# Hybrid decoder layer on eight cores: order of the first loads, of the first pair's units and of the recurrence steps

### What is the reference?

```python
z = _rmsnorm(h, g_mix) @ w_in                     # columns: q, f, i, og | ga, gb
fgate = lb + (1.0 - lb) * jax.nn.sigmoid(f)       # group A: 8 heads, key and value dim 128
S_t = diag(f_t) S_{t-1} + k_t v_t^T               # k = 1 - fgate, v = i, chunks of 64 tokens
o_t = S_t^T q_t                                   # then norm, * silu(og)
u = ga * jax.nn.sigmoid(gb)                       # group B: GLU
c = depthwise_conv31(u) + conv_b                  # then group norm, silu
h = h + concat(o_a, o_b) @ w_out
h = h + (silu(hf @ w_gate) * (hf @ w_up)) @ w_down   # hf = rmsnorm(h); a last rmsnorm gives y
```

### What was edited?

On SyncE's queue, x tile 4 and all behind it are issued when the first weight slab has landed. Only the identity is loaded ahead of the x tiles, the rest of the constants behind tile 3. The first pair runs its six "of" units, then its nine "ov" units, and its decay pieces stand five or six units earlier. ScalarE's squares and scalings of the x tiles have a table of their own (XS_AT). REC_AT and SMP_AT are new tables: units 18 to 22 carry no recurrence step. In the conv fronts, TensorE now runs slot steps behind each of the two matmul groups of a front unit. The load of wrep waits for the last sample step of pair 2.

```diff
-        FIRST = [("of", 0, 0), ("ov", 0, 0), ("ov", 0, 1), ("of", 1, 0), ("ov", 0, 2), ("of", 0, 1), ("ov", 0, 3),
-                 ("of", 1, 1), ("ov", 0, 4), ("ov", 0, 5), ("of", 0, 2), ("of", 1, 2), ("ov", 0, 6), ("ov", 0, 7),
-                 ("ov", 0, 8)]
+        FIRST = [("of", m, bi) for bi in range(3) for m in range(2)] + OWN[1]
...
-        X_AT = {0: (0, 1, 2, 3), 3: (4,), 5: (5,), 8: (6,), 10: (7, 8), 15: (9,), 16: (10,), 18: (11,), 19: (12,),
-                21: (13,), 22: (14,), 23: (15,), 24: (16,), 25: (17,)}
+        X_AT = {0: (0, 1, 2, 3), 2: (4, 5), 4: (6, 7, 8)}
+        X_AT.update({u: (9 + i,) for i, u in enumerate((12, 14, 16, 18, 19, 21, 22, 24, 25))})
+        XS_AT = {0: (("sq", 2), ("sc", 1), ("sq", 3), ("sq", 4), ("sc", 3), ("sq", 5)),
+                 2: (("sq", 6), ("sc", 5), ("sq", 7)), 4: (("sq", 8), ("sc", 7)),
+                 8: (("sq", 9),), 10: (("sq", 10), ("sc", 9)), 12: (("sq", 11),), 14: (("sq", 12), ("sc", 11)),
...
-        for _i, _u in enumerate((4, 6, 9, 13, 15, 19, 22, 25, 28, 31, 34, 38)):
+        for _i, _u in enumerate((9, 12, 15, 18, 19, 21, 22, 27, 31, 33, 35, 38)):
...
-        for _s, _u in enumerate([u for u in range(2, NU) if not SMP_AT[u]]):
+        for _s, _u in enumerate((2, 3, 4, 5, 6, 7, 8, 10, 11, 13, 14, 15, 16, 17, 23, 24, 25, 26, 27, 28, 29, 31, 32, 33,
+                                 34, 35, 36, 37)):
...
-        V_AT = [{11: ("scan", 0), 12: ("sub", 0), 13: ("scan", 1), 14: ("sub", 1), 15: ("k", 0), 17: ("k", 1),
+        V_AT = [{5: ("scan", 0), 6: ("sub", 0), 7: ("scan", 1), 8: ("sub", 1), 9: ("k", 0), 11: ("k", 1),
...
-        A_AT = [{10: (("ln", 0),), 11: (("ln", 1),), 13: (("exp", 0),), 15: (("exp", 1),)}]
+        A_AT = [{4: (("ln", 0),), 5: (("ln", 1),), 7: (("exp", 0),), 9: (("exp", 1),)}]
...
             for g in range(3):
                 for bi in range(3):
-                    front_unit(g, bi)
-                    for _ in range(2):
+                    for half in range(2):
+                        front_unit(g, bi, (half,))
                         for s in REC3_AT[n3]:
                             rec_step(3, s)
...
-            e.dma_start(out=cst, in_=cst_d).then_inc(d_cst.on(by=16), 16)
+            e.dma_start(out=ident_f, in_=cst_d[:, C_ID:C_ID + 128]).then_inc(d_id.on(by=16), 16)
             for i, (r0, n) in enumerate(xtiles):
                 b, j = xbuf(i)
+                if i == 4:
+                    e.wait_ge(d_wb[0].s, d_wb[0].at(0))
...
+                if i == 3:
+                    e.dma_start(out=cst[:, C_MASK:NCST], in_=cst_d[:, C_MASK:NCST]).then_inc(d_cst.on(by=16), 16)
...
             e.wait_ge(v_dec.s, v_dec.at("q", 3, 1))
+            e.wait_ge(p_smp.s, p_smp.at("o", 2, 3))
             e.dma_start(out=wrp[0:120, :], in_=wrep_d).then_inc(d_wrep.on(by=16), 16)
```

More of the change, by code:

```diff
@@ L225, in mix @@
             return mixA[:, c, :] if c < 8 else mixB[:, c - 8, :]
-        d_vec, d_cst = sig("d_vec"), sig("d_cst")
+        d_vec, d_id, d_cst = sig("d_vec"), sig("d_id"), sig("d_cst")
         d_x = [sig("d_x%d" % i) for i in range(5)]
@@ L279, in build_nc @@
             _u = _gp * NU + (27 if _gp == 0 else 0)
-            for _o, _st in ((7, ("t", 0, 0)), (8, ("t", 0, 1)), (11, ("t", 1, 0)), (12, ("t", 1, 1)), (16, ("s", 0)),
+            for _o, _st in ((6, ("t", 0, 0)), (8, ("t", 0, 1)), (11, ("t", 1, 0)), (13, ("t", 1, 1)), (16, ("s", 0)),
                             (17, ("s", 1))):
@@ L488, in pe @@
                             smp_step(gp - 1, gi, s)
-            e.wait_ge(v_c.s, v_c.at("end"))
+            e.wait_ge(v_c.s, v_c.at("cst"))
             ring = [0]
@@ L504, in front_bank, with front_unit @@
                 return j % 3
-            def front_unit(g, bi):
+            def front_unit(g, bi, halves=(0, 1)):
                 c0, n = CBL[bi]
@@ L512, in front_unit @@
                     e.wait_ge(d_wb[(gp % 2) * 2 + 1].s, d_wb[(gp % 2) * 2 + 1].at("c", gp))
-                feat(front_bank(), wg, m, xT3, c0, n).then_inc(p_cu.on("g", g, bi), 1)
-                feat(front_bank(), wa, m, xT3, c0, n).then_inc(p_cu.on("a", g, bi), 1)
+                if 0 in halves:
+                    feat(front_bank(), wg, m, xT3, c0, n).then_inc(p_cu.on("g", g, bi), 1)
+                if 1 in halves:
+                    feat(front_bank(), wa, m, xT3, c0, n).then_inc(p_cu.on("a", g, bi), 1)
             def back_conv(g):
@@ L780, in x_sq, with x_sc @@
                              accum_out=ssb[0:n, i:i + 1]).then_inc(a_x.on("sq", i), 1)
[L782 to L793, removed]
+            def x_sc(i):
+                n = xtiles[i][1]
+                e.wait_ge(g_x.s, g_x.at("rs", i))
+                if i >= 2:
+                    e.wait_ge(p_x.s, p_x.at(i - 2, 1))
+                e.activation(out=xnb[1][0:n, :], in_=xin[xbuf(i)[0]][0:n, :], func=AF.Copy,
+                             scale=ssb[0:n, 32 + i:33 + i]).then_inc(a_x.on("xn", i), 1)
             def rec_step(gp, s):
@@ L857, in act @@
                 for u, (kind, m, bi) in enumerate(UN[gp]):
-                    for i in (X_AT.get(u, ()) if gp == 0 else ()):
-                        x_slot(i)
+                    for part, i in (XS_AT.get(u, ()) if gp == 0 else ()):
+                        (x_sq if part == "sq" else x_sc)(i)
                     e.wait_ge(p_blk.s, p_blk.at(gp, u))
@@ L944, in act @@
                 for bi in range(3):
-                    front_unit(g, bi)
-                    for _ in range(2):
+                    for half in range(2):
+                        if half == 0:
+                            front_unit(g, bi)
                         for s in REC3_AT[n3]:
@@ L1060, in dve @@
                             op=ALU.subtract).then_inc(v_c.on("ct"), 1)
-            e.wait_ge(d_cst.s, d_cst.at())
+            e.wait_ge(d_id.s, d_id.at())
             e.tensor_copy(out=identb, in_=ident_f).then_inc(v_c.on("identb"), 1)
@@ L1066, in dve @@
             e.tensor_scalar(out=cc, in0=ct, scalar1=0.25, scalar2=-0.25, op0=ALU.mult, op1=ALU.add)
-            e.tensor_copy(out=indb, in_=cst[:, C_IND:C_IND + 64])
-            e.tensor_copy(out=dmb, in_=cst[:, C_DM:C_DM + 32])
             e.tensor_scalar(out=cw4, in0=cw4, scalar1=0.5, scalar2=None, op0=ALU.mult)
@@ L1271, in dve @@
                         x_tile(i)
+                    if (gp, u) == (0, 1):
+                        e.wait_ge(d_cst.s, d_cst.at())
+                        e.tensor_copy(out=indb, in_=cst[:, C_IND:C_IND + 64])
+                        e.tensor_copy(out=dmb, in_=cst[:, C_DM:C_DM + 32]).then_inc(v_c.on("cst"), 1)
                     for st in PRE_AT[gp * NU + u]:
@@ L1326, in dve @@
                 for bi in range(3):
-                    front_unit(g, bi)
-                    for _ in range(2):
+                    for half in range(2):
+                        if half == 1:
+                            front_unit(g, bi)
                         for s in REC3_AT[n3]:
```

### Where does the old version spend its time?

How to read it: one execution, slowest core, us unless ns; L and a number is a source line. 1 busy time by engine, 2 the same in 40 slices (tenths; PEclk the granted TensorE clock), 3 DMA queues, 4 the chain that set the end, 5 groups by cost and what they waited for, 6 DMA issues and landing times.

```text
span 1857.2 us, 33938 instructions; the slowest of 8 cores (1844.8 to 1857.2 us)
## 1 busy us (share of the span) xinstructions
PE 1710.9 (92%) x13900; PEld 1208.2 (65%) x13900; DVE 471.5 (25%) x911; ACT 487.1 (26%) x903; POOL 155.8 (8%) x140
## 2 busy tenths in 40 slices
PE   1789989899877998997999999999999999999997
PEld 1557767667644554445666666666665679999986
DVE  3272544534533312342111111111111100000005
ACT  3472454545444545211100000000000000010011
POOL 2111011011031000000000000000100000000000
PEclk9989999999987999997999999999999999999998
DMA  9757245262568693731668678667596687555555
GB/s 243 143 138 105 54 71 92 58 106 62 84 139 138 118 193 77 196 136 46 61 77 91 56 82 91 60 78 87 65 130 67 79 157 146 69 64 64 66 84 185
DMA packets 257636, 188.26 MB, mean 101 GB/s; under 512 B 5179, under 2 KB 248251, under 8 KB 253167
## 3 DMA queue, kind: packets, MB, share of 16 engines
q0 software_dynamic: 193792, 102.77, 48.4%
q1 hardware_dynamic: 63693, 83.32, 14.7%
HBM read 254.20 MB, written 27.91 MB: 152 GB/s over the span
## 4 chain that ended last, share of the span: by engine, by line
PE 85%; DMA 5%; ACT 4%; DVE 3%; issue 3%; DVEq 0%; POOL 0%; another core or an unknown queue 0%; ACTq 0%; POOLq 0%; SPq 0%
PE PS L450 50%; PE PS L755 17%; PE PS L473 6%; PE PS L676 5%; DMA arena<-w_in 3%; PE PS L532 2%; DMA arena<-w_up 2%; PE PS L737 1%; PE PS L648 0%; DMA arena<-xall 0%; PE PS L337 0%; DVE arena L1206 0%; PE PS L689 0%; PE PS L700 0%; PE PS L437 0%
## 5 line engine op out<-in xcount | busy, mean ns | idle before, releaser
L450 PE MATMUL PS<-arena 128*128 128x344 bf16 (+6 forms) x6528 | 999.7, 315 | 24.8 <-DMA arena<-w_in 18.1
L450 PEld LDWEIGHTS PS<-arena 128*128 128x128 bf16 x6528 | 639.3, 99 | 361.4 <-issue 30.3
L755 PE MATMUL PS<-arena 128*128 128x256 bf16 x2816 | 311.8, 274 | 0.8 <-DVE arena L1450 0.8
L755 PEld LDWEIGHTS PS<-arena 128*128 128x128 bf16 x2816 | 276.5, 98 | 34.3 <-issue 1.2
L1450 DVE TENSOR_TENSOR arena<-PS,arena 128x352 bf16<-128x352 f32 (+1 forms) x132 | 68.5, 519 | 559.6 <-PE PS L450 559.6
L1022 ACT ACTIVATE arena<-PS 128x352 f32<-128x352 f32 (+1 forms) x132 | 60.7, 460 | 560.9 <-PE PS L450 560.9
L473 PE MATMUL PS<-arena 128*128 128x256 bf16 (+1 forms) x1152 | 140.9, 278 | 2.5 <-DMA arena<-w_in 1.8
L473 PEld LDWEIGHTS PS<-arena 128*128 128x128 bf16 (+1 forms) x1152 | 110.0, 99 | 21.5 <-issue 3.6
L676 PE MATMUL PS<-arena 128*128 128x512 bf16 x448 | 102.4, 391 | 0.5 <-ACT arena L1011 0.5
L1040 ACT ACTIVATE arena<-arena 128x256 bf16<-128x256 f32 x64 | 26.7, 417 | 281.5 <-DVE arena L1486 281.5
L1486 DVE TENSOR_TENSOR arena<-PS,arena 128x256 f32<-128x256 f32 x64 | 27.2, 425 | 272.3 <-PE PS L755 263.3
(11 more groups left out here) (185 smaller groups left out, 1037.9 us busy)
## 6 DMA issues: line engine op xcount, KB each, us to landing
arena<-w_in POOLq DMA_DIRECT2D x24, 1024.0 KB, 11.9
arena<-xall SPq DMA_DIRECT2D x24, 1024.0 KB, 7.6
arena<-w_gate POOLq DMA_DIRECT2D x22, 1024.0 KB, 15.7
arena<-w_up POOLq DMA_DIRECT2D x22, 1024.0 KB, 20.3
arena<-w_down POOLq DMA_DIRECT2D x8, 2816.0 KB, 26.4
arena<-arena SPq DMA_DIRECT2D x128, 65.8 KB, 2.5
arena<-sh SPq DMA_DIRECT2D x16, 512.0 KB, 4.8
shn<-arena SPq DMA_DIRECT2D x16, 512.0 KB, 3.2
```

The lines of the kernel that those rows point to most:

```text
L450: ins = e.matmul(ps(b)[:, 0:n], w[:, k, m * 128:(m + 1) * 128], src3[:, k, c0:c0 + n], start=(k == 0), stop=(k == 15))
L755: ins = e.matmul(ps(j % 7)[:, 0:256], hm_[k][:, ti * 128:ti * 128 + 128], w[:, k, :], start=(k == 0), stop=(k == NFF - 1))
```

### What were the times without the change?

| what | value |
|---|---|
| time, median of 3 | 1863.52 us (1859.92 to 1960.56) |
| profiled execution | 1858.84 us, span of its slowest core (core 3) 1857.2 us |
| TensorE busy | 1710.9 us (92%) |
| VectorE / ScalarE / GpSimd busy | 471.5 / 487.1 / 155.8 us |
| first weight matmul starts (chain) | 50.38 us |
| first matmul of the conv itself, after the three fronts (chain) | 609.71 us |

### What did the forecast say?

TensorE, busy for 92% of the span, was taken to set the time. Start 18, fronts 18 and steady pairs 3 us sum to 39 us off about 1862 to 1863 us, giving 1824 us, range 1805 to 1844.

### Faster or slower?

Change in run time: -0.68%.

| | before | after |
|---|---|---|
| median (20 runs each, same chip) | 1864.54 us | 1851.74 us |
| ratio of after to before, 95% interval | | 0.9932 (0.9914 to 0.9951) |
| profiled execution, span of its slowest core | 1857.2 us (core 3) | 1845.0 us (core 5) |
| TensorE busy | 1710.9 us | 1707.3 us |

The account below looks back on a forecast made before the run.

Parts of the forecast that it names:

- The first slab should land at about 30 us: Start: with x tiles 4 to 8 held, four x tiles load first, then the first weight slab lands near 30 us.
- I expect it near 123, 18 us earlier: Start: the long matmul run opening the pre part moves from 141.66 us to near 123, gaining 18 us.
- The reordering hides part of it: Start: running units that need only the first slab first partly hides the held x tiles' next 20 us of loading.
- A recurrence step that leaves a decay unit saves little: 3 us: Three steady pairs: moving recurrence steps out of decay units saves 3 us.
- I take 18 us: Conv fronts with the last pair's recurrence: hidden waits and regained clock, less serial sample-state work, save 18 us.
- The mechanism: Conv fronts: a 2.4 us matmul group between every two slots hides waits and regains some 2.5 us per round.
- about half is hidden: Conv fronts: about half of TensorE's 37.6 us of waits is hidden by matmul groups between slots.
- what stands against the gain: Conv fronts: the serial load and scaling of the last sample states count against the gain; no separate size given.

Follow-up runs that it names:

- two further kernels that keep the old start: The kernel before with only the new REC_AT and SMP_AT tables, 1851.1 us; the changed kernel with its whole start as before, 1839.97 us.
- the tables alone: The kernel before with only the new REC_AT and SMP_AT tables and the later load of wrep: 1851.1 us, ratio 0.9926.
- tables with spread fronts: The changed kernel with its whole start as before, new step tables and spread fronts kept: 1839.97 us, ratio 0.9888.

### Why was the prediction wrong: an early slab did not start the first unit, and the units then waited for the x tiles?

The kernel became 0.7% faster (ratio 0.9932, 0.9914 to 0.9951), not 2%. The main cause: the start, which was to give 18 us, became 6.2 us longer (154.7 against 148.5 us to the first tanh of the pre part, mean of eight cores; 4 to 6 us with two further kernels that keep the old start), because the work on the x tiles stood in the engines' lists where TensorE had to wait for it. The rest of the change gave in sum roughly what was forecast for it (18.9 of 21 us, by two errors that cancel). With the start put back alone, the kernel took 1839.97 us, ratio 0.9888 (0.9841 to 0.9934). This interval meets that of the changed kernel, and 4.1 us of the difference lie in the start.

- **"The first slab should land at about 30 us": right.** It landed at 30.4 us on the core profiled, 50.1 us before.
- **"I expect it near 123, 18 us earlier": the step that failed.** This is the long matmul run of the pre part; it started at 150.97 us on the slowest core, 141.66 us before. The sum took the landing of the slab for the start of the work. But the first weight matmul started at 49.8 us (mean), 1.0 us earlier than before. Unit 0, the first group of 16 weight matmuls, needs x tile 3, and in both ScalarE's and VectorE's program work on tile 4 stood ahead of the last work on tile 3: the square of tile 4 ahead of the scaling of tile 3, and the scaling of tile 4 ahead of the store of tile 3. Tile 4 is one that the hold (tile 4 and later are loaded only behind the first slab) makes wait, so it landed at 45 us and everything for unit 0 came behind it. With that order mended on ScalarE alone nothing changed (start 154.4 us); mended on both engines the first matmul started at 33.0 us and the start took 147.6 us.
- **"The reordering hides part of it": it did the opposite.** Before, units of i (the value columns) stood between those of f (the gate columns), and the scaling of each odd tile was done ahead of them. In the change the six units of f run in pairs that each need two or three new tiles, and ScalarE squares a later tile and then scales the odd tile of the next pair only after it has evicted the pair before: 8.4 and 9.2 us passed between the pairs, most of it waiting. These gaps were there just as well with the hold taken out (start 156.3 us), and were gone with all nine own tiles worked ahead of unit 0 and no hold (143.0 us). The matmuls between the gaps also ran slowly: 32 matmuls of 384 columns took 7.78 us, while 16 at the full clock take 2.76 us in the kernel before. From 60 to 80 us (stretch, length, busy, matmuls, clock, DMA share, GB/s), before:

```profile
60.00:80.00 20.00, 17.20 (x165) 1.00 0.67 145
```

and after:

```profile
60.00:80.00 20.00, 11.66 (x84) 0.74 0.79 158
```

- **Even a start at 33 us was worth almost nothing against the kernel before.** With the order mended and the hold kept, TensorE did two units and then stood 10 us for tile 4, which landed 13 us after it was issued. Of 17.8 us gained at the first matmul 0.9 us was left at the end of the start, or 2 to 3 us against the other two kernels with the old start. The hold moved the wait. What keeps the part from the last unit of f to the long run as long as it is (59.2 us in the change, 58.6 us with the order mended, on their slowest cores) was not isolated.
- **"A recurrence step that leaves a decay unit saves little: 3 us": mis-sized.** It gave 8.6 us in the steady pairs with the tables alone, and 3.6 us at the head of the fronts. The wait of 6.6 us that I put down to the fronts, 19.9 us in total, was one wait in each of the three steady pairs: a sample's state update on VectorE queued behind scans. I read the row over 160 to 745 us without asking where its three cases lay. It fell to 6.5 us in total, and the clock over these pairs rose from 0.97 to 0.99 (148 to 519 us before, 158 to 520 us after).

- **The fronts, "I take 18 us": too much.** They became 11.6 us shorter, and 2.3 us came back in the conv behind them. Of the 11.6 us, the spreading itself has 9.3 us (86.9 to 77.6, tables alone against tables with spread fronts), 7.0 net. The mechanism was right (granted clock 0.83 before, 0.94 after over the fronts, in the windows below), and so was "about half is hidden" for the two waits that did lie in the fronts: 17.7 us before, 8.5 us after. But the 19.9 us of wait counted for it were not there, and the end is now set by a store: TensorE waited 6.5 us for the conv's diagonal tiles, which VectorE may write only when the last sample states have left the same memory, the last of them a store of 10.90 us. Before, the like wait was 2.4 us. The prediction named the sample states as what stands against the gain, with no price. The two waits, before and after:

```profile
PE PS L532 <- DVE arena L1305: 2.4, 1, 2.4
```

```profile
PE PS L539 <- DVE arena L1311: 6.5, 1, 6.5
```

The windows over the fronts, up to their last matmul (stretch, length, busy, clock, DMA share, GB/s), before:

```profile
516.20:607.30 91.10, 66.95 (x469) 0.83 0.73 135
```

and after:

```profile
510.10:593.50 83.40, 67.67 (x518) 0.94 0.86 157
```

Sum by the runs: start undone against before is 20.4 us in the mean span (1851.6 to 1831.2), against the 21 us that the prediction had for steady pairs and fronts together. That they agree is luck: the step tables, forecast at 3 us, gave 12.2, and the spreading, forecast at 18, gave 7.0 net, so errors of 9 and 11 us cancel. What is left open: why the stretch behind the conv is 1.9 us longer after than before and 1.6 us shorter with the start undone. It varies by more than that from core to core, and no run isolates it.

The Trainium skill, "DMA: Bandwidth & Descriptors", section "Issuing engines are not separate DMA queues", says that transfers issued by different engines run on the same 16 DMA engines and interleave. The trace agrees: the slab, issued by GpSimd at 1.6 us, landed at 50.1 us while SyncE's x tiles moved, and at 30.4 us when five of them were held.

### What carries over to other kernels?

A load that arrives early is worth what the next thing in every engine's static order lets through: before counting it, walk each engine's list from that load to the first unit, and look for work on a later, delayed tile that stands ahead of work on an earlier one, on all engines. When a wait row covers a long window, ask for it stage by stage before it is put into the sum of one stage. And when units are put into blocks, see what the units that stood between them were hiding.

### What did the runs show of the hardware?

While x tiles and weight slabs were both under way, the x tiles took nearly all of the bytes. In the first 35 us of the kernel before, SyncE's queue (q1) and GpSimd's (q0) moved (packets, MB, share of the 16 engines' time):

```profile
q1 hardware_dynamic: 1400, 8.84, 78.5%
q0 software_dynamic: 1070, 0.55, 16.0%
```

The rate was about 300 GB/s there, the slab landed only at 50.1 us, and with mostly slabs under way the rate was 130 to 198 GB/s. In the change the held tile 4, issued at 30.44 us with three more within 4 us of it, took 14.5 us to land. The granted clock went with TensorE's gaps: with the step tables alone the waits of 6.6 us, one per pair, fell to 2.5 us at the longest, and the average over 360 us was 1.00 where it had been 0.97. The Trainium skill, "TensorE: Matmul & The Clock Gate", section "What's actually happening", says that the clock goes to half rate when TensorE has been idle and back when it has been busy; the trace agrees: behind a wait of 21 us and one short run of transposes, matmuls of 384 columns came 0.32 us apart at first, which is 1.2 GHz, and 16 of them took 2.76 us further on, 0.17 us each, near 2.4 GHz.
